# Delta rule of a gated linear-attention block: triangular inverses built in 32 by 32 blocks

**Profiler page.** One profiled execution on the slowest core, in us unless ns is written; L12 is line 12 of the kernel. 1 busy time (PEld: TensorE's weight loads), 2 busy tenths in 40 slices (PEclk: granted clock), 3 DMA queues, 4 the chain that ended last, 5 costly groups with the idle time before them and its releaser, 6 DMA issues.

```text
span 2706.9 us, 31863 instructions
## 1 busy us (share of the span) xinstructions
PE 2637.4 (97%) x12365; PEld 1830.3 (68%) x12365; DVE 1326.5 (49%) x2847; ACT 632.7 (23%) x1156; POOL 317.6 (12%) x314
## 2 busy tenths in 40 slices
PE   8999999999999999999999998999999999999998
PEld 4777658898896655444444445588874474888887
DVE  2256556666552112000013875576766673777733
ACT  1155632313322123200011134222120022212101
POOL 0222124433342320000000000000000000000000
PEclk9999989999999999999999999999999999999999
DMA  4211111010112221344423210222223211222222
GB/s 191 78 47 54 56 47 47 32 48 32 47 45 96 93 90 63 140 171 171 157 107 124 78 47 23 75 82 94 78 94 116 102 50 63 86 86 94 78 94 78
DMA packets 32494, 226.98 MB, mean 84 GB/s; under 512 B 3552, under 2 KB 4192, under 8 KB 6112
## 3 DMA queue, kind: packets, MB, share of 16 engines
q1 hardware_dynamic: 30384, 219.50, 22.6%
q10 hardware_dynamic: 1968, 5.51, 0.6%
HBM read 222.90 MB, written 2.10 MB: 83 GB/s over the span
## 4 chain that ended last, share of the span: by engine, by line
PE 92%; DVE 4%; ACT 2%; issue 1%; POOL 0%; DMA 0%; DVEq 0%; ACTq 0%; POOLq 0%
PE psum L403 90%; DVE work L2834 1%; PE psum L902 1%; PE psum L1229 0%; DVE work L1805 0%; PE psum L2372 0%; PE psum L2690 0%; DVE work L1053 0%; DVE work L1799 0%; ACT work L616 0%; DMA mixT<-x_dram 0%; PE psum L3791 0%; ACT work L980 0%; PE psum L2047 0%; PE psum L1895 0%
## 5 line engine op out<-in xcount | busy, mean ns | idle before, releaser
L403 PE MATMUL psum<-hT,ring 128*128 128x256 f32 (+2 forms) x2872 | 544.6, 371 | 15.2 <-ACT work L1354 6.1
L403 PEld LDWEIGHTS psum<-hT,ring 128*128 128x128 f32 (+1 forms) x2872 | 377.5, 163 | 148.7 <-issue 100.1
L403 PE MATMUL psum<-work,ring 128*128 128x512 f32 (+1 forms) x1176 | 404.6, 496 | 4.8 <-ACT work L3619 2.4
L403 PE MATMUL psum<-work 128*128 128x128 f32 (+8 forms) x2390 | 327.4, 291 | 11.2 <-ACT work L2795 7.6
L403 PEld LDWEIGHTS psum<-work,ring 128*128 128x128 f32 x1176 | 221.8, 190 | 168.6 <-issue 146.4
L403 PEld LDWEIGHTS psum<-work 128*128 128x128 f32 (+2 forms) x2390 | 275.7, 178 | 62.6 <-issue 32.0
L403 PE MATMUL psum<-work,mixT 128*128 128x256 f32 (+2 forms) x1332 | 290.0, 380 | 1.2 <-DVE mixT L3834 0.7
L403 PE MATMUL psum<-xT,ring 128*128 128x256 f32 (+2 forms) x1184 | 287.3, 393 | 1.4 <-ACT mixT L757 1.3
L403 PEld LDWEIGHTS psum<-work,mixT 128*128 128x128 f32 (+1 forms) x1332 | 232.5, 183 | 48.1 <-issue 16.8
L403 PE MATMUL psum<-ring,work 128*128 (+1 forms) x568 | 247.0, 593 | 0.3 <-ACT work L2741 0.3
L403 PEld LDWEIGHTS psum<-xT,ring 128*128 128x128 f32 (+1 forms) x1184 | 207.7, 186 | 54.2 <-issue 27.4
(11 more groups left out here) (461 smaller groups left out, 2827.7 us busy)
## 6 DMA issues: line engine op xcount, KB each, us to landing
ring<-stream_dram SPq DMA_DIRECT2D x204, 1024.0 KB, 4.8
con<-consts_dram SPq DMA_DIRECT2D x1, 2953.0 KB, 13.4
mixT<-x_dram ACTq DMA_DIRECT2D x4, 512.0 KB, 6.2
work<-x_dram ACTq DMA_DIRECT2D x4, 512.0 KB, 6.1
out_dram<-mixT SPq DMA_DIRECT2D x4, 512.0 KB, 3.6
work<-p_dram ACTq DMA_DIRECT2D x1, 512.0 KB, 4.3
con<-ssm_dram ACTq DMA_DIRECT2D x1, 512.0 KB, 3.6
vec<-vecs_dram SPq DMA_DIRECT2D x1, 378.0 KB, 5.5
```

The costliest lines, as they stand in the source:

```text
L403: ins = self.eng.matmul(out, lhsT, rhs, start=start, stop=stop)
```

**Timings so far.**

- median of 3 runs: 2707.16 us (2706.61 to 2710.61)
- the profiled execution, its own time: 2709.38 us
- its span in the trace: 2706.9 us
- granted clock of TensorE, mean: 0.99
- TensorE busy: 2637.4 us (97%)
- its weight loads: 1830.3 us (68%)
- VectorE busy: 1326.5 us (49%)
- ScalarE busy: 632.7 us (23%)
- GpSimd busy: 317.6 us (12%)

**Computes.**

```python
# gated_delta_rule: chunks of 64 tokens, 8 heads of 128; SEQ = 512
a_mat = where(tril_strict, einsum('nbhid,nbhjd->nbhij', kbeta, kc) * decay_mat, 0)
t_mat = triangular_solve(eye + a_mat, eye)          # inverse of a 64x64 unit lower triangle
u = einsum('nbhij,nbhjd->nbhid', t_mat, vc * bc[..., None])
w = einsum('nbhij,nbhjd->nbhid', t_mat, kbeta * exp(gcum)[..., None])
attn_intra = where(tril, einsum('nbhid,nbhjd->nbhij', qc, kc) * decay_mat, 0)
def step(state, xs):
    v_new = ui - wi @ state
    o = qd @ state + ai @ v_new
    state = state * exp(gl) + kt^T @ v_new
```

**Patch.** Levels 0 to 4 of the inverse are confined to blocks of 32 by 32, so they are now computed as products of 32 by 32, each with its operands and its result on the same 32 partitions (`parts`: four blocks times four places, sixteen products). X, its transpose and the products are stored as 128 x 128 a head. X and its transpose lie side by side, and one subtraction updates both. Level 5 joins 32 to 64 by eight small products (`part_pairs`), and writes its quarter of a zeroed 128 x 512 tile, into which `own_blocks` copies the rest. Level 0 takes two rounds of small products against a 32 by 32 identity in place of eight transposes and a mask step. The projection pieces between the steps are dealt out anew, with the same total. VectorE's steps that don't belong to the levels (filters, the two key tiles, attention and query tiles, the output's tail) are placed between single steps of the levels, and the filters of the next pair's V0, K1 and V1 between the chunks. There are four padded tiles instead of three. In `chain_act` the SiLU steps of the next pair (`tapped_act`) come later among the copies of the split projection.

```diff
-                    ("rope_cos", T), ("rope_sin", T), ("level", 6 * P),
+                    ("rope_cos", T), ("rope_sin", T), ("level", 5 * 32), ("eye32", 32), ("room", 6 * P - 6 * 32),
...
-        lv[:, n] = upper if n == 0 else upper.T
-    put("level", lv)
+        lv[:, n] = upper.T
+    own = 32 * (i[:, None] // 32) + np.arange(32)[None]
+    put("level", np.stack([lv[i[:, None], n, own] for n in range(5)], 1))
+    put("eye32", i[:, None] == own)
...
-        pads = [a(3 + T) for _ in range(3)]
+        pads = [a(3 + T) for _ in range(3)] + [C("room")[:, 0:3 + T]]
+        def pad_of(i, t):
+            return pads[(TAPPED * i + t) % len(pads)]
...
+        PARTS = [slice(32 * q, 32 * q + 32) for q in range(4)]
+        def by_part(ap):
+            return ap[:, 0:P].rearrange("p (b n) -> p b n", b=NB)
...
-                self.level, self.aT, self.u = self.k_tail, self.kbT, self.dec
+                self.aT, self.u = self.kbT, self.dec
                 self.A, self.B, self.C = psum[:, s, :], psum[:, 2 + s, :], psum[:, 4 + s, :]
+                self.ax, self.x_prod, self.prod_xt = (self.A[:, P * n:P * n + P] for n in range(3))
+                self.both_prods = self.A[:, P:3 * P]
...
-                self.xinv, self.prod = self.vT, self.ksq
+                self.x, self.xt = ([by_part(self.vT[:, s, P * n:P * n + P]) for s in range(2)] for n in range(2))
+                self.x_and_xt = [self.vT[:, s, 0:2 * P] for s in range(2)]
+                self.prod = [by_part(self.ksq[:, s, :]) for s in range(2)]
...
-        OPENING = ("k_sum", "v_turned", "gcum_row", "beta_row", "k_turned", "kk", "x_turned", "qk")
+        OPENING = ("k_sum", "v_turned", "gcum_row", "beta_row", "k_turned", "kk", "qk")
...
+        def parts(e, out, products):
+            for b in range(NB):
+                for r in PARTS:
+                    ins = e.mm(by_part(out)[r, b, :], *products(b, r))
+            return ins
...
+        def part_pairs(e, out, products):
+            for b in range(NB):
+                for lo, hi in (PARTS[0:2], PARTS[2:4]):
+                    dst, lhsT, rhs = products(b, lo, hi)
+                    ins = e.mm(by_part(out)[dst, b, :], lhsT, rhs)
...
-            if i < PAIRS and t < TAPPED and TAPPED * i + t >= 3:
-                e.eng.wait_ge(S["filtered"], TAPPED * i + t - 2)
+            if i < PAIRS and t < TAPPED and TAPPED * i + t >= len(pads):
+                e.eng.wait_ge(S["filtered"], TAPPED * i + t - len(pads) + 1)
...
+                nc.vector.memset(h.xinvT, 0.0).then_inc(S["dve_chain"], 1)
...
-            split.some(e, 7)
+            split.some(e, 6)
             for s, h in enumerate(H):
-                e.eng.wait_ge(S["level"], nth(i, s))
-                four_turned(e, h.A, h.level).then_inc(S["opened"], 1)
+                e.eng.wait_ge(S["a"], nth(i, s))
+                parts(e, h.ax, lambda b, r: (blk(h.aT, b)[r, r], C("eye32")[r, :])).then_inc(S["ax"], 1)
+            split.some(e, 3)
+            for s, h in enumerate(H):
+                e.eng.wait_ge(S["prod"], level_nth(i, 0, s))
+                parts(e, h.prod_xt, lambda b, r: (d.prod[s][r, b, :], C("eye32")[r, :])).then_inc(S["prod_xt"], 1)
+            split.some(e, 3)
             for n in range(1, 6):
                 for s, h in enumerate(H):
-                    e.eng.wait_ge(S["x"], level_nth(i, n - 1, s) - 2 * i)
-                    four(e, h.A, lambda b: (blk(h.aT, b), blk(d.xinv[:, s, :], b))).then_inc(S["ax"], 1)
-                split.some(e, 6 if n in (2, 4) else 5)
+                    e.eng.wait_ge(S["xt"], level_nth(i, n - 1, s))
+                    if n < 5:
+                        ins = parts(e, h.ax, lambda b, r: (blk(h.aT, b)[r, r], d.x[s][r, b, :]))
+                    else:
+                        ins = part_pairs(e, h.ax, lambda b, lo, hi: (hi, blk(h.aT, b)[lo, hi], d.x[s][lo, b, :]))
+                    ins.then_inc(S["ax"], 1)
+                split.some(e, 5)
                 for s, h in enumerate(H):
-                    e.eng.wait_ge(S["xt"], level_nth(i, n - 1, s))
-                    e.eng.wait_ge(S["prod"], level_nth(i, n - 1, s) - 2 * i)
+                    e.eng.wait_ge(S["prod"], level_nth(i, n, s))
                     if n < 5:
-                        four(e, h.A, lambda b: (blk(h.xinvT, b), blk(d.prod[:, s, :], b))).then_inc(S["x_prod"], 1)
-                    if n == 1:
-                        e.eng.wait_ge(S["k_split"], nth(i, s))
-                    four(e, h.C, lambda b: (blk(d.prod[:, s, :], b), blk(h.xinvT, b))).then_inc(S["prod_xt"], 1)
-                split.some(e, 5)
+                        parts(e, h.x_prod, lambda b, r: (d.xt[s][r, b, :], d.prod[s][r, b, :]))
+                        ins = parts(e, h.prod_xt, lambda b, r: (d.prod[s][r, b, :], d.xt[s][r, b, :]))
+                    else:
+                        ins = part_pairs(e, h.prod_xt, lambda b, lo, hi: (lo, d.prod[s][hi, b, :], d.xt[s][hi, b, :]))
+                    ins.then_inc(S["prod_xt"], 1)
+                split.some(e, 4 if n in (2, 4, 5) else 5)
...
+                e.eng.wait_ge(S["k_split"], nth(i, s))
...
+            tapped_dve(e, i, Q0)
+            tapped_dve(e, i, Q1, 0, 2)
...
-            tapped_dve(e, i, Q0)
+            tapped_dve(e, i, Q1, 2, 4)
...
-                e.eng.wait_ge(S["a"], nth(i, s))
-                nc.vector.tensor_tensor(by_block(h.level), by_block(h.aT), bc1(C("level")[:, 0:P], NB), ALU.mult)\
-                    .then_inc(S["level"], 1)
-            for s, h in enumerate(H):
-                e.eng.wait_ge(S["level"], nth(i, s))
-                nc.vector.tensor_tensor(by_block(h.xinvT), bc1(ident, NB), by_block(h.level), ALU.subtract)\
-                    .then_inc(S["xt"], 1)
-            for s, h in enumerate(H):
-                e.eng.wait_ge(S["opened"], opening("x_turned", i, s))
-                nc.vector.tensor_tensor(by_block(d.xinv[:, s, :]), bc1(ident, NB), by_block(h.A), ALU.subtract)\
-                    .then_inc(S["x"], 1)
-            for s, h in enumerate(H):
-                e.eng.wait_ge(S["xt"], level_nth(i, 0, s))
+            def product(n, s, h):
+                e.eng.wait_ge(S["ax"], level_nth(i, n, s))
+                if n < 5:
+                    ins = nc.vector.tensor_tensor(d.prod[s], by_part(h.ax), bc1(C("level")[:, 32 * n:32 * n + 32], NB), ALU.mult)
+                else:
+                    for hi in PARTS[1::2]:
+                        ins = nc.vector.tensor_copy(d.prod[s][hi, :, :], by_part(h.ax)[hi, :, :])
+                ins.then_inc(S["prod"], 1)
+            def update(n, s, h):
+                e.eng.wait_ge(S["prod_xt"], level_nth(i, n, s))
+                e.eng.wait_ge(S["xt"], level_nth(i, n - 1, s))
+                if n < 5:
+                    ins = nc.vector.tensor_tensor(d.x_and_xt[s], d.x_and_xt[s], h.both_prods, ALU.subtract)
+                else:
+                    for lo, hi in (PARTS[0:2], PARTS[2:4]):
+                        ins = nc.vector.tensor_scalar(by_block(h.xinvT)[lo, :, hi], by_part(h.prod_xt)[lo, :, :], -1.0, None,
+                                                      ALU.mult)
+                ins.then_inc(S["xt"], 1)
+            def own_blocks(s, h):
+                e.eng.wait_ge(S["xt"], level_nth(i, 4, s))
+                for r in PARTS:
+                    nc.vector.tensor_copy(by_block(h.xinvT)[r, :, r], d.xt[s][r, :, :])
+            def keys_split(s, h):
                 e.eng.wait_ge(S["opened"], opening("k_turned", i, s))
-                nc.vector.tensor_tensor(by_block(h.k_tail), by_block(h.C), bc(e_cols[:, 0, :, 2 * i + s], P), ALU.mult)\
-                    .then_inc(S["dve_chain"], 1)
-                e.eng.wait_ge(S["dve_chain"], e.c["dve_chain"].next())
+                nc.vector.tensor_tensor(by_block(h.k_tail), by_block(h.C), bc(e_cols[:, 0, :, 2 * i + s], P), ALU.mult)
                 nc.vector.tensor_tensor(by_block(h.k_bg), by_block(h.C), bc(e_cols[:, 1, :, 2 * i + s], P), ALU.mult)\
                     .then_inc(S["k_split"], 1)
+            def attention(s, h):
+                e.eng.wait_ge(S["opened"], opening("qk", i, s))
+                nc.vector.tensor_tensor(h.attnT, h.B, h.dec, ALU.mult).then_inc(S["attn"], 1)
+            def decayed_query(s, h):
+                e.eng.wait_ge(S["silu"], TAPPED * i + (Q0, Q1)[s] + 1)
+                e.eng.wait_ge(S["eg"], nth(i, s))
+                nc.vector.tensor_tensor(h.qdT, d.qT[:, s, :], h.eg, ALU.mult).then_inc(S["qd"], 1)
+            for s, h in enumerate(H):
+                product(0, s, h)
+            for s, h in enumerate(H):
+                e.eng.wait_ge(S["prod"], level_nth(i, 0, s))
+                nc.vector.tensor_tensor(d.x[s], bc1(C("eye32"), NB), d.prod[s], ALU.subtract)
+                e.eng.wait_ge(S["prod_xt"], level_nth(i, 0, s))
+                nc.vector.tensor_tensor(d.xt[s], bc1(C("eye32"), NB), by_part(h.prod_xt), ALU.subtract).then_inc(S["xt"], 1)
             for n in range(1, 6):
```

(77 more changed lines are left out.)

**Outcome.** New time over old: 0.9827, so faster.

| | before | after |
|---|---|---|
| median of four runs, us | 2707.05 | 2660.9 (2657.99 to 2663.69) |
| span of the profiled execution, us | 2706.9 | 2661.9 |
| TensorE busy, us, and its records | 2637.4, 12365 | 2588.3, 15277 |
| VectorE busy, us | 1326.5 | 1285.1 |
| delta stage, from VectorE's first value step to its first merge step, us | 451.1 | 407.4 |

The ratio is 0.9827, 95% interval 0.981 to 0.9844: 46.1 us less. The stage itself is 43.7 us shorter, though TensorE has some 2900 records more.

A forecast was written before the change was run, and what follows sets the result against it. TensorE was taken to bound the delta stage: 8.8 us saved a pair, 35 us over four pairs, less some 8 us for changes between small and full products, gave 2680 us, range 2635 to 2735.

The forecast's parts named there:

- That TensorE's time bounds the delta stage, and work taken from VectorE is worth nothing by itself: Delta stage: TensorE busy 119.5 us of each 120, VectorE 76; TensorE waited for VectorE only 1.8 us in the opening.
- fewer nanoseconds of TensorE per level although there are four times as many products: Inverse's levels: 960 small records replace 224 full ones and eight transposes, 18.2 us a pair instead of 27.0, 8.8 saved.
- I take 19 ns: Inverse's levels: estimated price of one 32 by 32 record, chosen between 16 and 29 ns; break-even at 28 ns.
- The floor of 16 ns under the estimate: Low end for a small record: 65 ns records through eight weight columns in one group, brought to 16 by four places.
- The term for the kernel before: Six levels of a pair before: 224 full records 26.1 us, eight transposes 0.9 us, together 27.0 us.
- The cost of changing between small and full products: Inverse's levels: over twenty changes in a pair at about 0.1 us, some 8 us taken from the gain.
- The rival that was feared: Small products overlap badly: 45 ns a record, 43 us a pair, 16 more, about 2775 us; slower had chance 0.27.

**Why the prediction was right, and which terms of it were mis-sized.**

The forecast was 2680 us; it came to 2660.9, inside the range, and in the direction forecast, with 46 us gained instead of 27.

The main cause of these 46 us is that TensorE, which bounds the delta stage, spends less time on the levels of the inverse: 12.6 us a pair of heads instead of 25.8. Level for level, 32 records of full products that took 3.57 us became 128 records of products of 32 by 32 that take 1.24 (a product leaves two records).

**That TensorE's time bounds the delta stage, and work taken from VectorE is worth nothing by itself: right.** With VectorE's and ScalarE's steps placed as in the change, but full products kept, the kernel took 2707.2 us, ratio 0.9999. The change took 41 us off VectorE's busy time (1326.5 to 1285.1 us), but it had stood idle for 44 of each 120 us of the stage before.

**The main cause of the gain, fewer nanoseconds of TensorE per level although there are four times as many products: right in kind, mis-sized.** The step that missed is "I take 19 ns" a small record: it costs 8.6 ns (runs of 64 and 128 small records, called stretches here, last 0.69 and 1.24 us). The prediction had seen records that stream 128 columns overlap at 29 ns each in four column groups. A quarter of that, for 32 columns, is 7 ns, near what was measured; it expected issue or the weight load to hold short records far above this, and at rotating places they don't. The floor of 16 ns under the estimate came from dividing by four a 65 ns record whose neighbours stood in one column group; such a record is not the price of streaming 32 columns. With four products in a row at one place of the array the price is 19 ns and the kernel takes 2693.6 us, so about 33 of the 46 us hang on the rotation, by which each product stands at another place than the one before. The term for the kernel before was a little too high as well: 27.0 us a pair, from 3.73 us for 32 full records, where their starts give 3.57 and 25.8.

**The cost of changing between small and full products: right that there is one, mis-sized.** It was put at 0.1 us, twenty-odd times a pair, 8 us in all. There are twelve stretches in a pair, and each costs about 0.33 us for its two changes: 16 us. With the full products dealt out between the two heads' small ones (2664.9 us), forty stretches more ate the 7.9 us that the same run won back in waits.

**A term that was missing: TensorE waits for its own instructions.** The prediction put such waits at nothing, though the trace before had 4.4 us of them beside the 1024 overlapping records of the SSM stage. After the change TensorE waits 9.3 us in nine places of the delta stage where no engine holds it. With the small groups issued twice the kernel took 2766.7 us and these waits grew to 53.0 us, at distances of 128 and 256 records, which is 256 and 512 instructions. In the changed kernel the two waits at 462.02 and 466.12 us stand 3 + 4 + 6 + 114 = 127 records apart, and the others within a pair 510 to 512. The instruction queue moved 1.98 MB in 121 packets after, 1.62 MB in 99 before, 16.4 KB a packet; with the small groups issued twice it moved 149, one more for every 256 instructions added. The Trainium skill, Runtime: NRT & Kernel Launch, section "Instruction fetch mechanics", says that an engine's instructions are refilled in blocks of 16 KiB, 256 instructions. By that rule the waits fall on block boundaries, and the traces agree. The same section calls fetching hidden behind the pace of issue; here it is not, as the 9.3 us show. That the fetch causes the waits rests on these distances and on the growth with the instructions. No run changed the fetch itself.

The sum, from starts to starts: the levels of a pair took 25.8 us before (28 groups of eight full records at 0.89, and 0.87 for the transposes). After they take 10.3 in small stretches (six of 64 at 0.69, four of 128 at 1.24, two of level 5 at 0.62), and 2.3 more in the full records behind them. That saves 13.2 us a pair, 52.8 over four. The new waits of 9.3 us come off and the old 1.8 are gone: 45.3 us, against 43.7 measured in the stage and 46.1 in all.

**The rival that was feared, 45 ns a record and about 2775 us because places that differ in rows and columns overlap badly: it didn't occur.** In a run with extra products over all 128 rows and 32 columns of weights, these and the small ones both went at 12 ns a record in stretches of 32, so neighbours in different column groups overlap whether their rows differ or not. Whether different rows in one column group would do isn't known.

The Trainium skill, TensorE: Matmul & The Clock Gate, section "Back-to-back issue gap", puts the isolated gap for 1 to 64 columns at about 25 ns. The small records here follow each other every 8.6 ns, and the measurement decides. By the page's figure 960 records would take 24 us a pair, an estimate, and with the changes between the kinds nothing would be gained.

**What to carry to other kernels.**

Where a block-diagonal product fills only a quarter of the array, cut it to its blocks if TensorE bounds the stage, and order the products so that neighbours use different column groups: here 32 full records that took 3.57 us became 128 small ones that take 1.24, but 2.67 with four products in a row at one place. Count the stretches of small products among full ones (0.3 us each for the changes) and keep an eye on instructions per microsecond: near 128 records in 4 to 5 us TensorE began to wait for its next ones. A step that leaves an engine with time to spare is worth nothing by itself; look at the waits before counting it.

**What was not expected of the hardware.**

Two things. First, the waits at multiples of 256 instructions. Between waits at 434.25, 439.35 and 447.68 us the kernel with its small groups issued twice used 256 instructions in 5.1 us and twice as many in 8.3 us, and the changed kernel one such block in 4.1 (462.02 to 466.12). Over all neighbouring waits of the doubled kernel's levels it was one block in 3.5 to 5.7 us, however fast TensorE could have gone. Second, issuing more small work slowed the full work: after several waits, of 2 us among them, the granted clock of a 10 us stretch was 0.84 and ten full records took 3.71 us instead of 2.35, which fits 1.2 GHz for most of them, against 2.4 GHz before.
